# Fixed places in SBUF with waits by shared bytes, early loads, reordered heads and a mask added in PSUM

## What was changed

All SBUF tiles get fixed byte offsets for the whole program, and `place` registers which key covers which bytes. A write to a key then also waits for the last writer and the readers of every key of another tile that shares bytes with it; `barrier()` is gone. Loads of the next stage are issued before the current one ends, and the last block's layer norm of D and of E is handed to the next stage. The order of head pairs and dilations is (pair 0: 1, 4, 16; pair 1: 16, 4, 1). The denominators are stored, inverted and spread in quarters of 1024 tokens. The mask (0 or -1e9) is put into PSUM by a matmul with the identity ahead of the score matmuls, and the multiplication on VectorE is gone. The cast to bf16 in D is shared by ScalarE and GpSimd, and the layer norm of E runs in the down-projection.

```diff
+    def place(self, key, owner, lo, hi):
+
+        self.reg[key] = (owner, lo, hi)
+        self.alias = {}
+
...
+    def overlaps(self, k):
+        got = self.alias.get(k)
+        if got is None:
+            got = ()
+            if k in self.reg:
+                o, lo, hi = self.reg[k]
+                got = tuple(q for q, (o2, a, b) in self.reg.items() if o2 != o and a < hi and lo < b)
+            self.alias[k] = got
+        return got
...
+            for q in self.overlaps(k):
+                t = self.lastw.get(q)
+                if t is not None:
+                    toks.append(t)
+                toks.extend(self.readers.get(q, ()))
...
-    def barrier(self):
-        toks = [(self.sem[e], self.cnt[e], "bar") for e in COMPUTE if self.cnt[e] > 0]
-        latest = {}
-        pool_sems = set(id(x) for x in self.dsem["pool"])
-        for t in self.all_dma_tokens:
-            if id(t[0]) in pool_sems:
-                continue
-            latest[id(t[0])] = t
-        toks.extend((t[0], t[1], "bar") for t in latest.values())
-        for e in self.engs:
-            self.pending[e].extend(toks)
-        self.lastw = {k: v for k, v in self.lastw.items() if isinstance(k, tuple) and k[0] == "wb"}
-        self.readers = {}
...
+        def at(name, off, shape, dt, key=None, dims=()):
+
+            t = nc.alloc_sbuf_tensor_at(name, list(shape), dt, offset=BASE + off)
+            size = (2 if dt == BF16 else 4) * math.prod(shape[1:])
+            if key is not None:
+                part = size // math.prod(dims)
+                for n, ix in enumerate(itertools.product(*[range(d) for d in dims])):
+                    sc.place(key(*ix), name, off + n * part, off + (n + 1) * part)
+            return t
...
+        oT_all = at("oT_all", 2560, [128, 2, S], BF16, lambda pp, b: ("oT", pp, b), (2, NB))
+        wga = at("wga", 18944, [128, KC, 1024], BF16)
...
+        acc = at("acc", 48640, [128, 2, 2, S], F32, lambda pp: ("acc", pp), (2,))
+        QT, KT, VT = [], [], []
+        for u, o_ in enumerate((144384, 114176)):
+            QT.append(at("QT%d" % u, o_, [128, S], BF16))
+            KT.append(at("KT%d" % u, o_ + 8192, [128, S], BF16))
+            VT.append(at("VT%d" % u, o_ + 16384, [128, 36, 192], BF16, lambda c, u=u: ("VT", u, c), (36,)))
+            for hh, q, part in itertools.product(range(2), range(3), range(2)):
+                sc.place(("QT", u, hh, q, part), "QT%d" % u, o_, o_ + 8192)
...
+        hf3 = [at("hfD%d" % i, o_, [128, KC, TB], F32, lambda kc, i=i: ("hf%d" % i, kc), (KC,)) for i, o_ in enumerate((48640, 81408, 97792))]
+        wgb = at("wgb", 65024, [128, KC, 1024], BF16)
+        wo = at("wo", 114176, [128, KC, 1024], BF16)
...
+        hbD = at("hbD", 144384, [128, 2, KC, TB], BF16, lambda s, kc: ("hb%d" % s, kc), (2, KC))
...
+        wr = [at("wr%d" % s, o_, [128, KC, 512], BF16, lambda s=s: ("wr", s)) for s, o_ in enumerate((2560, 10752, 18944, 27136, 35328, 65024))]
...
+        wq_off = (81408, 87552, 2560, 8704, 18944, 27136, 33280)
+        wq = [at("wq%d" % i, o_, [128, KC, c1 - c0], BF16, lambda i=i: ("wq", i)) for i, (o_, (c0, c1)) in enumerate(zip(wq_off, wcols))]
+        hbA = [at("hbA%d" % s, o_, [128, KC, TB], BF16, lambda kc, s=s: ("hbA%d" % s, kc), (KC,)) for s, o_ in enumerate((73216, 65024))]
...
+        r0 = [at("r0%d" % s, 143456 + 16384 * s, [128, KC, TB], F32, lambda kc, s=s: ("r0%d" % s, kc), (KC,)) for s in range(3)]
...
+            groups = [(0, 0), (0, 1), (0, 2), (1, 2), (1, 1), (1, 0)]
...
+                    load_qk(0, 0, 3584, range(7), (0,))
+                    load_v(0, "early")
+                    sc.dma("sp", mask_b[:], mask_bd, reads=[("wb", "mask")], writes=["mask_b"])
...
+            load_qk(0, 3584, S, (7,), (1,))
+            load_v(0, "late")
...
+                ps2 = (0,) if n == 0 and 256 * h + 320 <= 3584 else (0, 1)
+                qk = [(k_, u, hh, q, w) for k_ in ("QT", "KT") for hh in range(2) for q in range(3) for w in ps2]
+                for hh in range(2):
+                    q_ = 2 * s_ + hh
+                    sc.op("pe", lambda e: e.matmul(B8[q_], mask_b[:, 2048:2176], mask_b[:, 512 * mk:512 * mk + 512], start=True, stop=False),
+                          reads=["mask_b"], writes=["bank%d" % q_])
+                for i, (chunk, m0, q0, nq, col, oc_) in enumerate(parts):
+                    for hh in range(2):
+                        ps_ = slice(64 * hh, 64 * hh + 64)
+                        q_ = 2 * s_ + hh
+                        sc.op("pe", lambda e: e.matmul(B8[q_][:, col:col + nq], seq(KT, g, r, m0, 128, ps_, u), seq(QT, g, r, q0, nq, ps_, u),
+                                                       start=False, stop=(i == len(parts) - 1)),
+                              reads=qk, writes=["bank%d" % q_])
+                sc.op("act", lambda e: e.activation(out=Pm[:, pr], in_=ps_all[:, 2 * s_:2 * s_ + 2, :], func=AF.Exp, scale=0.125),
+                      reads=["bank%d" % (2 * s_), "bank%d" % (2 * s_ + 1)], writes=[("Pm", pr)])
+
...
-                    sc.op("dve", lambda e: e.tensor_tensor(out=Pm[:, pr].rearrange("p a b -> p (a b)"), in0=Pm[:, pr].rearrange("p a b -> p (a b)"),
-                                                           in1=mask_b[:, mk, :], op=ALU.mult),
-                          reads=[("Pm", pr), "mask_b"], writes=[("Pm", pr)])
...
+                if n in (0, 3):
...
+            def finish_a(pp, j):
+                ts = slice(1024 * j, 1024 * j + 1024)
+                for hh in range(2):
+                    sc.dma("sp", zd[2 * pp + hh:2 * pp + hh + 1, ts], acc[64 * (1 - hh):64 * (1 - hh) + 1, pp, hh, ts], reads=[("acc", pp)], writes=[("zd", pp, hh, j)])
+                for hh in range(2):
+                    sc.dma("sp", zt[:, j, hh, :], zd[2 * pp + hh, ts].rearrange("(p m) -> p m", p=128), reads=[("zd", pp, hh, j)], writes=[("zt", j, hh)])
+
+            def finish_b(pp, j):
+                ts = slice(1024 * j, 1024 * j + 1024)
+                zk = [("zt", j, 0), ("zt", j, 1)]
+                sc.op("dve", lambda e: e.reciprocal(out=zt[:, j], in_=zt[:, j]), reads=zk, writes=zk)
+                for hh in range(2):
+                    sc.dma("sp", rzd[2 * pp + hh, ts].rearrange("(p m) -> p m", p=128), zt[:, j, hh, :], reads=[zk[hh]], writes=[("rzd", pp, hh, j)])
+                for hh in range(2):
+                    srcz = rzd[2 * pp + hh:2 * pp + hh + 1, ts]
+                    srcz = bass.AP(tensor=srcz.tensor, offset=srcz.offset, ap=[(0, 64), (1, 1024)])
+                    sc.dma("sp", rz[64 * hh:64 * hh + 64, j % 2, :], srcz, reads=[("rzd", pp, hh, j)], writes=[("rz", j % 2, hh)])
+
+            def finish_c(pp, j):
+                ts = slice(1024 * j, 1024 * j + 1024)
+                for hh in range(2):
+                    ps_ = slice(64 * hh, 64 * hh + 64)
+                    sc.op("dve", lambda e: e.tensor_tensor(out=oT_all[ps_, pp, ts], in0=acc[ps_, pp, hh, ts], in1=rz[ps_, j % 2, :], op=ALU.mult),
+                          reads=[("acc", pp), ("rz", j % 2, hh)], writes=[("oT", pp, 2 * j), ("oT", pp, 2 * j + 1)])
+
...
+            def when(u_, f):
+                todo.setdefault(u_, []).append(f)
+            for j in range(4):
+                when(50 + 3 * j, lambda j=j: finish_a(0, j))
+                when(55 + 3 * j, lambda j=j: finish_b(0, j))
+                when(60 + 3 * j, lambda j=j: finish_c(0, j))
+                when(85 + 4 * j, lambda j=j: finish_a(1, j))
+            for j in range(3):
+                when(89 + 4 * j, lambda j=j: finish_b(1, j))
+            when(92, lambda: finish_c(1, 0))
+            when(96, lambda: finish_c(1, 1))
+            when(71, lambda: load_h(0))
+            when(72, lambda: load_c(0))
+            when(73, load_wgb)
+            for kc in range(KC):
+                when(82 + kc, lambda kc=kc: cast(0, kc, "act"))
+            for gi in range(4):
+                when(90 + gi, lambda gi=gi: window(0, gi))
+            LAG = 2
+            load_qkv(1)
+            for ui in range(len(units) + LAG):
...
+            load_wo()
+            load_c(1)
+            mix()
...
+                            finish_c(1, 2)
+                        if oc == 1:
+                            finish_b(1, 3)
+                        if oc == 2:
+                            finish_c(1, 3)
+                    if nxt:
...
+                                    cast(b + 1, kc, "act")
                             if oc >= 4:
-                                cast(b + 1, 2 * (oc - 4))
-                                cast(b + 1, 2 * (oc - 4) + 1)
-                        if l == 0:
-                            if oc in (1, 4, 6):
-                                issue_cast(early_casts, 2, [])
...
+            load_block(0)
+            first = {}
+            for i in (0, 4):
+                first[i] = (wload("w_up", DFF + 128 * i, 512), wload("w_up", 128 * i, 512))
```

(195 more changed lines are left out.)

1001 lines of the change are left out of this document (399 added, 602 removed).

## What the kernel has to compute

```python
# S = 4096 tokens, D_MODEL = 1024, 2 layers; 12 heads of 64 in 3 groups of 4 (head slots)
h = layer_norm(x, ln0_g, ln0_b)
for i in range(DEPTH):
    proj = h @ w_in[i]                                     # 1024 x 4864
    q, k, v, c, gl = jnp.split(proj, splits, axis=-1)
    q, k = rope on 16 of the 64 elements of each head
    # per group (window, dilation) = (128,1), (512,4), (2048,16): query i attends
    # i + j*dil, |j| <= 64; softmax; groups combined per head slot by their denominators
    attn_b = dilated_attention_branch(q, k, v) @ w_attn_out[i]
    # centred means over 2, 4, 8, 16 tokens minus identity, 128x128 map per group, scale
    pool_b = multiscale_pool_branch(c, w_pool[i], pool_scale[i]) @ w_pool_out[i]
    g_a, g_b = jnp.split(jax.nn.sigmoid(gl), 2, axis=-1)
    mixer = (g_a * attn_b + g_b * pool_b) @ w_o[i]
    h = layer_norm(DN_ALPHA * h + mixer, ln1_g[i], ln1_b[i])
    # up-projection to 2 x 2816, depthwise conv of width 3, gelu(gate) * val, down-projection
    ffn = gated_conv_ffn(h, w_up[i], conv_w[i], conv_b[i], w_down[i])
    ple = (p[i] @ w_ple[i]) * jax.nn.sigmoid(h @ w_ple_gate[i])
    h = layer_norm(DN_ALPHA * h + ffn + ple, ln2_g[i], ln2_b[i])
return h
```

## Where the time went without the edit

| what | value |
|---|---|
| time, median of 3 runs | 5020.53 us (5018.56 to 5021.61) |
| profiled execution, its own time | 5070.47 us |
| span of the profiled core (the slowest) | 5068.9 us |
| spans of the eight cores | 4948.8 to 5068.9 us |
| mean granted TensorE clock, by core | 0.875 to 0.905 of full |
| TensorE matmul busy | 4219.3 us, 83% |
| VectorE, ScalarE, GpSimd busy | 3070.4, 2259.0, 1467.6 us |
| share of PE in the chain that ended last | 66% |

### One profiled run, no edit

How to read it: one execution, slowest core, us unless ns; L and a number is a source line. 1 busy time by engine, 2 the same in 40 slices (tenths; PEclk the granted TensorE clock), 3 DMA queues, 4 the chain that set the end, 5 groups by cost and what they waited for, 6 DMA issues and landing times.

```text
span 5068.9 us, 70464 instructions; the slowest of 8 cores (4948.8 to 5068.9 us)
## 1 busy us (share of the span) xinstructions
PE 4219.3 (83%) x20136; PEld 1967.6 (39%) x20136; DVE 3070.4 (61%) x4202; ACT 2259.0 (45%) x3387; POOL 1467.6 (29%) x1300
## 2 busy tenths in 40 slices
PE   5993748888599999998869764888859999999997
PEld 2441313333244444444434332333325444444443
DVE  6770757776566666665622156677746666666555
ACT  4662623444455555454423253344434444444443
POOL 0000016555233333333300000455533333223222
PEclk9996759888799999999989966898879999888887
DMA  9778845621666676657466594443226555555553
GB/s 209 202 194 166 150 110 125 142 84 55 185 201 199 200 212 211 206 174 216 129 184 175 144 179 102 127 118 112 72 100 203 182 180 181 178 180 175 167 164 100
DMA packets 699494, 810.34 MB, mean 160 GB/s; under 512 B 72840, under 2 KB 613128, under 8 KB 694024
## 3 DMA queue, kind: packets, MB, share of 16 engines
q1 hardware_dynamic: 620912, 695.46, 46.1%
q0 software_dynamic: 50128, 68.43, 9.6%
q10 hardware_dynamic: 28080, 41.94, 2.3%
HBM read 704.05 MB, written 228.98 MB: 184 GB/s over the span
## 4 chain that ended last, share of the span: by engine, by line
PE 66%; DVE 11%; issue 9%; DMA 4%; SPq 4%; POOL 3%; ACT 2%; DVEq 0%; POOLq 0%; ACTq 0%
PE bank L145 66%; SPq L145 4%; DVE yg_u L145 2%; POOL hbD_u L145 1%; DVE yv_u L145 1%; DVE rE_u L145 1%; DVE varD_u L145 1%; DMA wrE_u<-w_up_b 1%; DVE hfD_u L145 1%; DVE sga_u L145 1%; DVE sgb_u L145 1%; DMA cT_u<-cd 1%; DVE acc_u L145 1%; DMA r_u<-xT 1%; POOL acsD_u L145 0%
## 5 line engine op out<-in xcount | busy, mean ns | idle before, releaser
L145 PE MATMUL bank<-hbE_u,wrE_u 128*128 128x458 bf16 (+3 forms) x7488 | 1601.5, 375 | 152.1 <-DMA wrE_u<-w_up_b 98.9
L145 PEld LDWEIGHTS bank<-hbE_u,wrE_u 128*128 128x128 bf16 x7488 | 754.9, 101 | 976.1 <-issue 217.3
L145 POOL TENSOR_TENSOR gT_u<-yg_u,yv_u 128x456 bf16<-128x456 f32 (+1 forms) x396 | 480.9, 1214 | 1030.2 <-PE bank L145 814.3
L145 PE MATMUL bank<-gT_u,wrE_u 128*128 128x456 bf16 (+1 forms) x3168 | 683.8, 374 | 43.4 <-POOL gT_u L145 42.2
L145 DVE SCALAR_TENSOR_TENSOR yv_u<-bank,cw_s,yv_u 128x456 f32<-128x456 f32 (+1 forms) x792 | 544.9, 688 | 151.0 <-PE bank L145 53.9
L145 DVE SCALAR_TENSOR_TENSOR yg_u<-bank,cw_s,yg_u 128x456 f32<-128x456 f32 (+1 forms) x792 | 546.0, 689 | 84.3 <-PE bank L145 21.0
L145 PE MATMUL bank<-hbA_u,wqkv_u 128*128 128x512 bf16 x2048 | 456.4, 383 | 72.3 <-issue 44.1
L145 PEld LDWEIGHTS bank<-gT_u,wrE_u 128*128 128x128 bf16 x3168 | 322.3, 102 | 382.7 <-issue 57.9
L145 ACT ACTIVATE yg_u<-yg_u 128x456 f32<-128x456 f32 (+1 forms) x396 | 230.7, 583 | 352.0 <-DVE yg_u L145 349.0
L145 ACT ACTIVATE sqE_u<-rE_u 128x456 f32<-128x456 f32 (+1 forms) x126 | 73.5, 584 | 671.2 <-DVE rE_u L145 671.2
L145 ACT ACTIVATE yv_u<-bank,cw_s 128x456 f32<-128x456 f32 (+1 forms) x396 | 285.6, 721 | 129.8 <-PE bank L145 98.5
(11 more groups left out here) (127 smaller groups left out, 5319.3 us busy)
## 6 DMA issues: line engine op xcount, KB each, us to landing
wrE_u<-w_up_b SPq DMA_DIRECT2D x180, 1024.0 KB
wrE_u<-w_down_b SPq DMA_DIRECT2D x72, 1024.0 KB
wrE_u<-w_ple_gate_b SPq DMA_DIRECT2D x36, 1024.0 KB
hfD_u<-hA SPq DMA_DIRECT2D x32, 1024.0 KB
hB<-hfD_u SPq DMA_DIRECT2D x32, 1024.0 KB
hfE_u<-hB SPq DMA_DIRECT2D x16, 1824.0 KB
wrE_u<-w_down_b SPq DMA_DIRECT2D x36, 768.0 KB
w_up_b<-w_up POOLq DMA_DIRECT2D x44, 512.0 KB, 12.3
```

The lines of the kernel that those rows point to most:

```text
L145: getattr(eng, fn[0])(*fn[1], **fn[2]).then_inc(sem, inc)
```

## Forecast, written ahead of the run

TensorE was taken to bound the kernel inside its stages and idle at the seams between them. Gains of 310 + 90 + 30 + 30 - 60 = 400 us gave a forecast of 4620 us, range 4500 to 4740.

## Measured

The kernel now needs 4.7% less time.

The changed kernel takes 0.9528 of the time before (95% interval 0.9503 to 0.9552), about 4784 us against 5020.53. The forecast was 4620 us with a range from 4500 to 4740, so the direction was right and the gain, about 237 us, is little more than half of the 400 that were forecast. In some executions the cores of one die run at a lower clock; the ratios and the rows shown from here on leave those out, but the earlier trace rows come from such a core, core 7.

The account below looks back on a forecast made before the run.

Parts of the forecast that it names:

- of about 360 us at seams I keep 50 for transfers that still have to follow their stores: Seams between stages: taking out the barriers and loading first tiles early gains about 310 us, all on the path.
- 90 for slow matmuls and small waits in the same stretches: Same seams: short pieces of half-clock matmul and small waits outside the four counted rows of waits give another 90 us.
- Normalisation out of the up-projection, put at 30 us: Feed-forward (E): normalisation moved out of the vector-heavy up-projection gains 30 us.
- The mask matmuls, charged 60 us: Attention: two mask matmuls of 512 columns lengthen each of 64 TensorE-filled units by a microsecond, costing about 60 us.
- The cast split between engines, put at 30 us: Cast to bf16, for which TensorE waits 58.4 us: splitting it between two engines gains 30 us.
- The strongest way to slower: TensorE at low pace through all 192 units (200 us), new waits in every seam: about 5060 us; chance of slower 0.04.

## Afterwards

### Why the prediction was right in direction and wrong in size

**Main cause.** The kernel became faster, to 0.9528 of its time (about 237 us), for two reasons. A little over half is the removal of the seams, the stretches between stages in which TensorE stood at a barrier and then at first loads: with the seams put back and all else changed the ratio was 0.9791 (0.9730 to 0.9852). Most of the rest is the feed-forward (E) of the second layer: on core 1, without its first up-projection, it fell from 1102 to 1017 us, and it stayed at 1019 with the seams back. TensorE's waits there for VectorE's and GpSimd's tiles of the up-projection, about 60 us before, are gone, which points to the layer norm that was taken out of it; no run tried that alone.

**The failed step: "of about 360 us at seams I keep 50 for transfers that still have to follow their stores".** The prediction added 90 for slow matmuls and small waits in the same stretches, so the seams stood in its sum at 400 us. The gaps were there, 396 us on core 1 when they were put back, and they vanished. But 250 of those came back inside the next stages, and only 146 were gained. The prediction read a seam's idle time as removable because its single waits were long; it didn't ask what TensorE would wait for next.

*Into the feed-forward (E): nothing gained.* Gap plus first up-projection took 126 us in each layer before, and 130 and 132 after. The early weights removed the 53 us gap, but the last normalisation of the stage before, D, now runs beneath the up-projection, and its stores stood in SyncE's queue ahead of later weights. SyncE stood 46 us at a store that wasn't ready, with the DMA engines at 1 GB/s for 20 of them. With those stores alone moved to ScalarE's queue the first up-projection fell from 128 and 130 us to 107 and 105, and the kernel to a ratio of 0.9452. Of DMAs started by several engines, the Trainium skill ("DMA: Bandwidth & Descriptors", section "Issuing engines are not separate DMA queues") says that this only saves the time to start them, usually small. Here the measurement decides otherwise, 21 and 26 us a phase: what the second issuer saved in this kernel is the wait of later transfers behind one that wasn't ready.

*Most of what was left* was two engines taking turns: one chunk of normalisation crosses from VectorE to ScalarE in each step, ahead of ScalarE's next eviction, so each engine waited about 3 us for the other. With ScalarE's part of the chunk one step later as well, the phase was 85 and 82 us; with the seams back it was 75 and 73. The Trainium skill ("PSUM — Partial Sum Buffer", section "Engine vs sequencer instructions") calls the queues of VectorE and ScalarE strictly first in, first out; the trace agrees, with 3.39 us of idle ScalarE in front of a normalisation and the eviction behind it.

*Into attention: 18 us of two seams.* From the end of A to the end of B took 254 and 236 us before, 252 and 220 after. In layer 0 the wait was less the barrier's than that of the transfers of K and V, which need stored tokens: after the change TensorE waits 43 us for them inside attention. By windows of core 1 (us; busy us and instructions of TensorE's matmuls and weight loads, VectorE, ScalarE and GpSimd; granted clock, DMA share, GB/s), before and then after:

```profile
411.00:439.00 28.00, 0.74 (x12) 0.69 (x14) 0.00 (x0) 0.00 (x0) 4.94 (x7) 0.55 1.03 185
439.00:489.00 50.00, 3.34 (x32) 2.09 (x30) 1.90 (x3) 5.64 (x6) 4.19 (x7) 0.50 1.08 178
```
```profile
431.00:472.00 41.00, 22.08 (x213) 11.06 (x212) 0.00 (x0) 23.70 (x32) 5.99 (x8) 0.83 1.07 179
472.00:512.00 40.00, 22.62 (x154) 10.80 (x154) 9.26 (x9) 12.40 (x13) 2.65 (x5) 0.71 1.03 150
```

The DMA engines were already fully busy in that seam, and they still are; TensorE now works through half of it and waits in pieces. The DMA share of the seam was the number to read: into D it was 0.58 and into the second layer's A 0.38, and those gave their time back. Into E it was 0.40, so a low share alone doesn't promise the gain. This rests on the traces and on attention taking only 187 and 190 us, once started, when the seams were put back; no run removed K and V's transfers. In layer 1 they explain little: TensorE waits 7 us for K there and 30 for VectorE's additions (18 before), and why those hold it up longer is open.

*Into the merge (D) and the second layer's projections (A): gained,* 46 and 40 us for D in the two layers and 37 for A, as argued.

**Normalisation out of the up-projection, put at 30 us: too little in one layer, hidden in the other.** The second layer's E gained 85 us. The first layer's gained nothing, 1095 us before and after, since there the 27 casts of the next layer's weights, as many as before, became the limit: TensorE's wait for the streamed weights went from none that the trace shows to 64.5 us, and with the casts moved to D it was 7.2 and that stretch fell to 1028.

**The mask matmuls, charged 60 us: no such cost was seen.** The charge took the pace of dilation 16 before as fixed, 1.13 us for the score matmuls and 1.03 for the value matmuls with TensorE full. After, the same unit has three pieces (timeline of TensorE, core 1; mask, scores, values, and the next unit's mask):

```profile
542.87 0.59 PE L152 MATMUL bank<-mask_b 128*128 128x512 bf16 x2
543.40 1.13 PE L152 MATMUL bank<-QT,KT 64*128 64x256 bf16 x4
544.46 0.61 PE L152 MATMUL bank<-Pm,VT 128*128 128x256 bf16 x4
544.90 0.59 PE L152 MATMUL bank<-mask_b 128*128 128x512 bf16 x2
```

It still starts anew every 2.0 us (542.87, 544.90). The granted clock, 0.51 in such a stretch before, near the lower of its two levels, is 1.00 here, the upper, and the value matmuls take 0.61 us instead of 1.03, about what the mask costs. With the mask alone put back on VectorE the clock there was 0.50 and the value matmuls 1.03 us again, at the same 2.0 us a unit, and attention took 256 and 212 us against 252 and 219. So in this kernel the mask matmuls brought the upper level and paid for themselves. That run kept the waits for K and V; what the mask costs without them wasn't tried.

**A loss that wasn't forecast: 21 us in the first stage.** The first cosine table stood behind a store of the first normalised block on SyncE's queue, which waits for that block; VectorE waited 24.3 us. With the table asked for ahead of the store, that wait was gone and the stage fell from 388 to 364 us.

**The cast split between engines, put at 30 us,** moved TensorE's wait for it only from 58.4 to 50.1 us. The strongest way to slower, low pace in all attention units and new waits in every seam, came true in part: the waits did return, in two of four kinds of seam, but the low pace didn't spread, and the granted clock in attention rose from 0.67 to 0.83 in layer 0.

### What to carry to other kernels

Look at the DMA share inside a seam before pricing it: where the DMA engines were already full, removing the barrier here mostly spread the same wait. When a stage's tail is moved beneath the next stage, look at each in-order queue that it now shares: keep stores that wait on late results off the queue that feeds the next stage, and try issuing the second engine's half of a two-engine step one step later. Compare stretches that hold a seam and the stage after it together, since a gap of zero says nothing by itself.

### What the runs showed of the hardware

Four score matmuls with a moving operand of every 16th token took 1.13 us at a granted clock of 0.51 and again 1.13 us at 1.00, while the value matmuls beside them went from 1.03 to 0.61 us. So the clock didn't set the pace of the strided ones; why is open. Two more matmuls a unit came with the upper clock level and so cost nothing in that stretch. They brought it: in the changed kernel with the mask alone back on VectorE, the clock in the same stretch was 0.50 and a unit again took 2.0 us, with TensorE busy all the time in both.
